# A fused attention and expert layer: third projection group in halves, gates for eight tokens at a time, second shift's load moved

**Profiler page.** One profiled execution on the slowest core, in us unless ns is written; L12 is line 12 of the kernel. 1 busy time (PEld: TensorE's weight loads), 2 busy tenths in 40 slices (PEclk: granted clock), 3 DMA queues, 4 the chain that ended last, 5 costly groups with the idle time before them and its releaser, 6 DMA issues.

```text
span 965.3 us, 16466 instructions
## 1 busy us (share of the span) xinstructions
PE 945.0 (98%) x6378; PEld 856.7 (89%) x6378; DVE 729.6 (76%) x1420; ACT 477.1 (49%) x860; POOL 126.9 (13%) x70
## 2 busy tenths in 40 slices
PE   7999999999999999999999999999999999999997
PEld 5988798899999999999999999888888888888785
DVE  5859788559999978999999985655555555686656
ACT  5453665454444544444444444455555444555454
POOL 3000000059889800000000000000000000000000
PEclk9999999999999999999999999999999999999999
DMA  9998745125666555555455555666666666966563
GB/s 349 358 408 345 312 197 218 66 71 188 181 181 189 177 175 153 155 155 157 157 159 159 154 153 178 194 192 190 193 191 194 195 197 196 361 197 191 183 190 122
DMA packets 48799, 192.63 MB, mean 200 GB/s; under 512 B 5297, under 2 KB 7505, under 8 KB 47442
## 3 DMA queue, kind: packets, MB, share of 16 engines
q1 hardware_dynamic: 48626, 191.52, 59.5%
q0 software_dynamic: 96, 0.05, 0.1%
HBM read 190.48 MB, written 1.07 MB: 198 GB/s over the span
## 4 chain that ended last, share of the span: by engine, by line
PE 87%; DVE 4%; DMA 4%; SPq 2%; ACT 1%; issue 1%; POOL 0%; ACTq 0%; DVEq 0%
PE banks L1138 23%; PE banks L1114 13%; PE banks L1118 12%; PE banks L1115 12%; PE banks L1145 12%; DMA win<-in_w_in 4%; PE banks L1129 3%; PE banks L774 2%; PE banks L794 1%; PE banks L779 1%; DVE sc_w L1257 1%; PE banks L750 1%; PE banks L1094 1%; PE banks L837 1%; PE banks L841 1%
## 5 line engine op out<-in xcount | busy, mean ns | idle before, releaser
L1550 DVE TENSOR_TENSOR lo<-raw,hi 128x1024 fp32r<-128x1024 f32 x213 | 266.8, 1253 | 157.6 <-ACT hi L650 156.2
L650 ACT ACTIVATE hi<-raw 128x1024 fp32r<-128x1024 f32 x255 | 270.5, 1061 | 170.1 <-PE banks L1145 168.6
L1114 PE MATMUL banks<-h2r,hi 128*128 128x256 f32 x1024 | 256.5, 288 | 0.0
L1115 PE MATMUL banks<-h2r,hi 128*128 128x256 f32 x1024 | 251.1, 283 | 0.0
L1138 PE MATMUL banks<-hi,wsplit 128*128 128x512 f32 x992 | 245.5, 390 | 0.5 <-DVE wsplit L1643 0.5
L1138 PEld LDWEIGHTS banks<-hi,wsplit 128*128 128x128 f32 x992 | 186.2, 188 | 39.7 <-issue 1.2
L1115 PEld LDWEIGHTS banks<-h2r,hi 128*128 128x128 f32 x1024 | 196.5, 192 | 0.0
L1114 PEld LDWEIGHTS banks<-h2r,hi 128*128 128x128 f32 x1024 | 196.1, 191 | 0.0
L456 POOL TENSOR_TENSOR lo<-raw,hi 128x1024 fp32r<-128x1024 f32 x42 | 118.7, 2841 | 204.3 <-ACT hi L650 204.0
L1118 PE MATMUL banks<-h2r,lo 128*128 128x256 f32 x1024 | 143.7, 283 | 0.2 <-POOL lo L456 0.2
L1145 PE MATMUL banks<-lo,wsplit 128*128 128x512 f32 x496 | 132.6, 389 | 0.0
(11 more groups left out here) (243 smaller groups left out, 957.3 us busy)
## 6 DMA issues: line engine op xcount, KB each, us to landing
raw<-in_u_t SPq DMA_DIRECT2D x128, 512.0 KB, 3.6
raw<-in_v_b SPq DMA_DIRECT2D x128, 512.0 KB, 3.5
wq<-in_wq SPq DMA_DIRECT2D x2, 4096.0 KB, 18.3
sh_w<-in_w_mod SPq DMA_DIRECT2D x8, 512.0 KB, 13.3
sc_w<-in_w_mod SPq DMA_DIRECT2D x8, 512.0 KB, 13.5
win<-in_w_in SPq DMA_DIRECT2D x8, 512.0 KB, 14.9
win<-in_w_in SPq DMA_DIRECT2D x1, 4096.0 KB, 21.1
sc_w<-in_w_mod SPq DMA_DIRECT2D x2, 2048.0 KB, 23.6
```

Of the source, the lines that this page charges most:

```text
L650: nc.scalar.activation(high_at(n), raw[n % RAW][:, :], ACT.Copy).then_inc(high_ready, 1)
L1114: nc.tensor.matmul(dst, w, h2r[:, 0, c, :], start=(c == 0), stop=False)
L1115: nc.tensor.matmul(dst, w, h2r[:, 1, c, :], start=False, stop=False)
L1550: nc.vector.tensor_tensor(lo_t[n % RAW][:, :], raw[n % RAW][:, :], high_at(n).bitcast(F32), ALU.subtract).then_inc(vector_low, 1)
```

**Old kernel.**

- median of 3 runs: 968.33 us (966.96 to 970.75)
- the profiled execution: 967.14 us, span 965.3 us
- TensorE busy: 945.0 us, 98%
- VectorE busy: 729.6 us, 76%
- ScalarE busy: 477.1 us, 49%
- granted TensorE clock, mean: 0.998
- HBM read: 190.48 MB, 198 GB/s over the span

**Task.**

```python
def reference(x, c, rel_bias, w_ada, b_ada, norm1_g, w_in, diff_lambda, diff_subln_g,
              w_out, norm2_g, peer_wq, peer_keys, peer_u, peer_v, final_g):
    # x (1, 256, 1024), c (1, 1024), w_ada (1, 1024, 6144), w_in (1, 1024, 3072), peer_u, peer_v (1, 16384, 1024)
    c_act = jax.nn.silu(c)
    mod = c_act @ w_ada[l] + b_ada[l]
    sh1, sc1, g1, sh2, sc2, g2 = jnp.split(mod, 6, axis=-1)
    h = rmsnorm(x, norm1_g[l]) * (1.0 + sc1[:, None]) + sh1[:, None]
    proj = h @ w_in[l]                       # q, k, v of 4 differential and 8 block-sparse heads
    ...                                      # both attentions, causal, with a relative-position bias
    mix = jnp.concatenate([d_out, m_out], axis=-1) @ w_out[l]
    x = x + g1[:, None] * mix
    h2 = rmsnorm(x, norm2_g[l]) * (1.0 + sc2[:, None]) + sh2[:, None]
    x = x + g2[:, None] * peer(h2, peer_wq[l], peer_keys[l], peer_u[l], peer_v[l])
    return rmsnorm(x, final_g)

def peer(h, wq, sub_keys, exp_u, exp_v):     # 16384 experts, 8 heads, the best 16 of each
    ...                                      # e: indices of the chosen experts, g: softmax of their scores
    act = jax.nn.gelu(jnp.einsum('td,thkd->thk', hc, exp_u[e]), approximate=False)
    return jnp.einsum('thk,thkd->td', g * act, exp_v[e])
```

**Change tried.**

- `x`'s first 128 rows are loaded ahead of the two small vectors of `c`; the load of `small_cols` is issued by GpSimd behind its constants instead of first.
- Group 11, the last one of the input projection, joins `HALVED`; its high part is made by ScalarE in unit 7 and its rest by VectorE in unit 8. In unit 1, `step_part` for group 8 stands behind the exponentials of unit 2.
- The first half of `g1`'s weights goes to the place at `R[0]` instead of `R[1]`. The place at `R[0]` is also where `sh2`'s weights go, so their load waits until the first four of the eight sums of `g1` are done.
- Gates are made for eight tokens at a time instead of four, before every second `u` block instead of every one, in two PSUM banks instead of one. The one-hot matrices have one buffer instead of two.

```diff
-HALVED = (7, 8)
+HALVED = (7, 8, 11)
-GT = 4
+GT = 8
-        g1_w = [at(f"g1_w{n}", w, [P, DC // 2, D]) for n, w in enumerate((R[1], R[4]))]
+        g1_w = [at(f"g1_w{n}", w, [P, DC // 2, D]) for n, w in enumerate((R[0], R[4]))]
-        step_high = [... for n, w in enumerate((R[3] + 4096, R[4]))]
+        step_high = [... for n, w in enumerate((R[3] + 4096, R[4], R[3] + 4096))]
-        oh2 = at("oh2", M0 + 256, [P, 2, GQ, KEYS, PT], F16)
-        keys_h = at("keys_h", M0 + 768, [P, 2, SEQ], F16)
+        oh2 = at("oh2", M0 + 512, [P, GQ, KEYS, PT], F16)
+        keys_h = at("keys_h", S0, [P, 2, SEQ], F16)
...
-            return GT * min(max(n - GATE_AT, 0), NG)
-
-        def g_bank(g):
-            return (6, 7, 2, 3)[g % 4]
+            return GT * groups_before(n)
+
+        def groups_before(n):
+            return min(max((n - GATE_AT + 1) // 2, 0), NG)
+
+        def group_at(n):
+            return n // 2 if n >= 0 and n % 2 == 0 and n // 2 < NG else None
+
+        def g_banks(g):
+            return banks[:, 2:4, :] if g % 2 else banks[:, 6:8, :]
...
+            sp.dma_start(xs[:, 0, :], x[0:P, :]).then_inc(x_in[0], 16)
             sp.dma_start(c_line[:, :], c_row).then_inc(crow_in, 16)
             sp.dma_start(ccol[:, :], c_col).then_inc(c_in, 16)
-            for t in range(TT):
-                sp.dma_start(xs[:, t, :], x[t * P:(t + 1) * P, :]).then_inc(x_in[t], 16)
+            sp.dma_start(xs[:, 1, :], x[P:2 * P, :]).then_inc(x_in[1], 16)
...
-            sp.wait_ge(group_done, HALVED[-1] + 1)
+            sp.wait_ge(group_done, HALVED[1] + 1)
             for n in range(2):
                 load("g1" + "ab"[n], g1_w[n], w_gate[0][:, n * DC // 2:(n + 1) * DC // 2, :])
...
             sp.wait_ge(sc2_read, DC // 2)
+            sp.wait_ge(ada_step, DC // 2)
             load("sh2a", sh2_full, w_mod[2])
             sp.wait_ge(acc_ready, 1)
             load("wo", full["wo"], w_out)
...
         def _(pool):
-            pool.dma_start(small_cols[:, :], cols).then_inc(small_in, 16)
             pool.dma_start(rel[:, :], rel_t).then_inc(rel_in, 16)
             ...
+            pool.dma_start(small_cols[:, :], cols).then_inc(small_in, 16)
...
             for a in range(UNITS):
-                if a == 1:
-                    step_part(1)
                 if a + 1 < UNITS:
                     exps(a + 1)
+                if a in (1, 7):
+                    step_part(1 if a == 1 else 2)
...
             def gates(g):
                 pe.wait_ge(onehot_ready, g + 1)
-                if g >= 4:
-                    pe.wait_ge(gates_out, g - 3)
+                if g >= 2:
+                    pe.wait_ge(gates_out, g - 1)
                 for k in range(GT):
+                    out = g_banks(g)[:, k // 4, k % 4 * KEYS:(k % 4 + 1) * KEYS]
                     for e in range(GP):
-                        last = nc.tensor.matmul(bank[g_bank(g)][:, k * KEYS:(k + 1) * KEYS], oh1[:, g % 2, k // PT, :, k % PT],
-                                                oh2g[:, g % 2, e, k // PT, :, k % PT], start=(e == 0), stop=(e == GP - 1))
+                        last = nc.tensor.matmul(out, oh1[:, k // PT, :, k % PT], oh2g[:, e, k // PT, :, k % PT],
+                                                start=(e == 0), stop=(e == GP - 1))
...
-                if 0 <= n - GATE_AT < NG:
-                    gates(n - GATE_AT)
+                if group_at(n - GATE_AT) is not None:
+                    gates(group_at(n - GATE_AT))
                 u_block(n)
...
-                if a in (0, 2):
-                    step_rest(a // 2)
+                if a in (0, 2, 8):
+                    step_rest((0, 2, 8).index(a))
...
             def onehots(g):
-                if g >= 2:
-                    ve.wait_ge(gates_ready, g - 1)
+                if g >= 1:
+                    ve.wait_ge(gates_ready, g)
```

More of the change, by code:

```diff
@@ L111, in hybrid_peer_layer @@
                       "win1a": [at(f"win1a_high{n}", R[3] + 6144 + 512 * n, [P, D // 2], F32R) for n in range(2)]}
-        step_high = [at(f"step_high{n}", w, [P, DC, GW], F32R) for n, w in enumerate((R[3] + 4096, R[4]))]
+        step_high = [at(f"step_high{n}", w, [P, DC, GW], F32R) for n, w in enumerate((R[3] + 4096, R[4], R[3] + 4096))]
         high_of = [at(f"high{n}", w, [P, DC, GW], F32R) for n, w in enumerate((R[3], R[3] + 2048, M0))]
@@ L169, in hybrid_peer_layer @@
         iota_t = at("iota_t", M0, [P, GQ, KEYS, PT], F16)
-        oh2 = at("oh2", M0 + 256, [P, 2, GQ, KEYS, PT], F16)
-        keys_h = at("keys_h", M0 + 768, [P, 2, SEQ], F16)
+        oh2 = at("oh2", M0 + 512, [P, GQ, KEYS, PT], F16)
+        keys_h = at("keys_h", S0, [P, 2, SEQ], F16)
         chosenT = at("chosenT", M0 + 1536, [P, 3, SEQ])
         part_h = at("part_h", M0 + 2304, [P, GP, SEQ], F16)
-        oh1 = at("oh1", M0 + 2560, [P, 2, GQ, KEYS, PT], F16)
-        oh2g = at("oh2g", M0 + 3072, [P, 2, GP, GQ, KEYS, PT], F16)
+        oh1 = at("oh1", M0 + 2560, [P, GQ, KEYS, PT], F16)
+        oh2g = at("oh2g", M0 + 3072, [P, GP, GQ, KEYS, PT], F16)
         g2b = at("g2b", G20, [P, D])
@@ L524, in step_part @@
                 sc.wait_ge(loaded[name], 16)
-                sc.wait_ge(group_done, WHOLE)
+                sc.wait_ge(group_done, HALVED[0] + 1 if n == 2 else WHOLE)
                 nc.scalar.activation(step_high[n][:, :, :], full[name][:, :, col:col + GW], ACT.Copy
@@ L674, in keep_gates @@
             def keep_gates(g):
-                n = GATE_AT + g + 1
+                n = GATE_AT + 2 * g + 1
                 sc.wait_ge(gates_used, g + 1)
                 nc.scalar.activation(act[:, n:BLOCKS, g * GT:(g + 1) * GT],
-                                     bank[g_bank(g)].rearrange("p (k j) -> p j k", k=GT)[:, n:BLOCKS, :],
+                                     g_banks(g).rearrange("p b (k j) -> p j (b k)", j=BLOCKS)[:, n:BLOCKS, :],
                                      ACT.Copy).then_inc(gates_out, 1)
@@ L696, in _ @@
                     gelu(n - 1)
-                if 0 <= n - 2 - GATE_AT < NG:
-                    keep_gates(n - 2 - GATE_AT)
+                if group_at(n - 2 - GATE_AT) is not None:
+                    keep_gates(group_at(n - 2 - GATE_AT))
                 if n == EXP_AT:
@@ L1605, in onehots @@
             def onehots(g):
-                if g >= 2:
-                    ve.wait_ge(gates_ready, g - 1)
+                if g >= 1:
+                    ve.wait_ge(gates_ready, g)
                 def rows(of):
                     return spread(of[:, g * GT:(g + 1) * GT].rearrange("p (q k) -> p q k", k=PT), 2, KEYS)
-                nc.vector.tensor_tensor(oh2[:, g % 2, :, :, :], iota_t[:, :, :, :], rows(keys_h[:, 1, :]),
+                nc.vector.tensor_tensor(oh2[:, :, :, :], iota_t[:, :, :, :], rows(keys_h[:, 1, :]),
                                         ALU.is_equal).then_inc(second_ready, 1)
-                nc.vector.tensor_tensor(oh1[:, g % 2, :, :, :], iota_t[:, :, :, :], rows(keys_h[:, 0, :]),
+                nc.vector.tensor_tensor(oh1[:, :, :, :], iota_t[:, :, :, :], rows(keys_h[:, 0, :]),
                                         ALU.is_equal)
@@ L1618, in onehots @@
                 for e in range(GP):
-                    last = nc.vector.tensor_tensor(oh2g[:, g % 2, e, :, :, :], oh2[:, g % 2, :, :, :],
-                                                   rows(part_h[:, e, :]), ALU.mult)
+                    last = nc.vector.tensor_tensor(oh2g[:, e, :, :, :], oh2[:, :, :, :], rows(part_h[:, e, :]), ALU.mult)
                 last.then_inc(onehot_ready, 1)
             def gate_acts(g):
-                n = GATE_AT + g + 1
+                n = GATE_AT + 2 * g + 1
                 ve.wait_ge(gates_ready, g + 1)
                 ve.wait_ge(act_out, n)
-                src = bank[g_bank(g)].rearrange("p (k j) -> p j k", k=GT)
+                src = g_banks(g).rearrange("p b (k j) -> p j (b k)", j=BLOCKS)
                 toks = slice(g * GT, (g + 1) * GT)
@@ L1636, in late @@
                 ve.wait_ge(act_out, n + 1)
-                ve.wait_ge(gates_out, min(n - GATE_AT, NG))
+                ve.wait_ge(gates_out, groups_before(n))
                 nc.vector.tensor_tensor(act[:, n, 0:before], gelu_out[:, n % 2, 0:before], act[:, n, 0:before], ALU.mult
@@ L1660, in _ @@
                     onehots(0)
-                if 0 < n + 1 - GATE_AT < NG:
-                    onehots(n + 1 - GATE_AT)
+                if n > GATE_AT - 2 and group_at(n + 1 - GATE_AT) not in (None, 0):
+                    onehots(group_at(n + 1 - GATE_AT))
                 if GATE_AT < n - 1 < BLOCKS:
                     late(n - 1)
-                if 0 <= n - 1 - GATE_AT < NG:
-                    gate_acts(n - 1 - GATE_AT)
+                if group_at(n - 1 - GATE_AT) is not None:
+                    gate_acts(group_at(n - 1 - GATE_AT))
                 if n + 2 < STREAM:
```

**After the run.** Change in run time: +0.55%.

| | before | changed |
|---|---|---|
| median | 967.82 us (6 runs, 966.96 to 970.75) | 972.91 us (6 runs, 971.27 to 974.06) |
| ratio to before | | 1.0055 (95% interval 1.0044 to 1.0066) |
| profiled execution | 967.14 us, span 965.3 us | 973.05 us, span 971.2 us |
| VectorE busy | 729.6 us | 718.0 us |
| granted TensorE clock, mean | 0.998 | 0.990 |

What follows compares the result with a forecast made beforehand. VectorE and then TensorE were taken to set the pace in the attention, TensorE in the gate stretch. From 968.3, plus 2.8 for the stall and minus 1.4 for the gates, gave 969.7 us, range 966.2 to 972.6.

Steps and rivals of the forecast that it cites:

- Where the late load bites: Attention: second shift's load, waiting for the first gate's fourth sum, lands near 111.3 us; VectorE stalls 3.0 us past 108.25.
- I carry plus 2.8 us to the output projection: Attention, behind VectorE's stall: of the 3.0 us delay, 2.8 us was claimed to reach the output projection.
- With almost no slack: Attention: variance of the heads and exponentials of unit 12 (112.41 us) stand behind the stall, with almost no slack claimed.
- The start: Ahead of the stall: x earlier starts loads about 0.8 us sooner; VectorE's split at 69.46 us comes another 0.9 sooner.
- Group 11 in halves: Attention, before the stall: two stretches of 3.46 us each shorten by about 0.6 us, but this is lost in the stall.
- The gates: Gate stretch, TensorE always busy: half as many changes save 32 times 0.04 to 0.05, or 1.3 to 1.6 us.

**Why the prediction missed: the stall was priced by its length, and TensorE's clock was left out.**

Forecast were 969.7 us (966.2 to 972.6) against 968.3; measured were 972.91 against 967.82, with 5.1 us lost where 1.4 were forecast. The main cause of the loss is the load of the second shift's weights, which the change makes wait for four sums of the first gate: VectorE stalls for it, TensorE runs dry, and TensorE's clock falls to half for the work behind the stall. With that one wait added, and nothing else, the kernel before took 973.18 us instead of 967.25. With the load in two pieces, of which only one waits, everything else of the change kept, the kernel took 964.23 us.

- **Where the late load bites.** The prediction said that the shift would be issued near 98.6 us, land near 111.3 and stall VectorE behind the sums of the gate. Right in kind: the trace has issue at 99.15, landing at 112.4 and a wait of 5.7 us. The size was off by about 1.2 us: the load took 13.3 us where that of a like one, 12.7, was taken, and it was issued 0.6 us later than forecast. The stall moved the first use from 108.25 to 112.46 us, 4.2 us instead of 3.0.
- **"I carry plus 2.8 us to the output projection": this is the step that failed.** It treated the stall as a pure shift of what comes behind it. The output projection came 8.03 us later (132.36 against 124.33). TensorE had no work for 5.92 us, its granted clock went from 1.00 to 0.50, that is from 2.4 to 1.2 GHz, and stayed there until about 129 us: the second half of the first gate's row (two multiplications of 512 columns) took 2.08 us in the chain against 1.12 where the clock held, a unit's transpositions 0.43 against 0.22, its scores 1.16 against 0.63. With six spare multiplications of 128x512 in the idle time the clock stayed at 1.00 and the kernel took 969.57 us instead of 972.91, although VectorE waited just as long. In that trace a first use 5.2 us late became 4.5 us at the output projection, so of the 8.0 us the delay itself is about 3.5 (4.2 less the same 0.7). The half clock is the other 4.5: from that half row to the start of the output projection it took 15.89 us, nearly all of it at half clock, and 11.35 us both with the spare multiplications and with the load in two pieces. The runs of the kernel before with the wait alone say the same: five with a mean clock of 0.991 to 0.994 took 972.17 to 974.86 us, the one whose clock held at 0.998 took 969.32.
- The Trainium skill, page "TensorE: Matmul & The Clock Gate", section "What's actually happening", says that the throttled level is the default and that activity releases it. By that rule the stall had to be asked for what it does to TensorE; this case's traces agree with it on the fall, with 1.00 before the idle time, 0.50 behind it, and 1.00 throughout where the idle time was filled. The return is less plain in them: TensorE's row was busy throughout 118 to 128 us, and the granted clock stayed at 0.50 all the while.
- **"With almost no slack" behind the stall** was nearly right: 0.2 us of slack were allowed, and 0.7 us were absorbed.
- **The start.** Loading x first and freeing the exponentials of unit 2 were forecast to give 1.7 us. With group 11 and the shift's load put back, the output projection started 0.94 us sooner than before. VectorE's split of group 8 did start 1.0 us sooner, but the loads behind x did not gain 0.8: the third weight piece was issued at 43.75 us instead of 44.21. Single traces scatter nearly as much: with the spare multiplications, which stand far behind it, that piece was issued at 44.87 us and the split started at 69.24, not at 68.47. How much of the 0.9 comes from the order of the exponentials and how much from x was not separated.
- **Group 11 in halves** was said to be gained in front of the stall and lost in it. It was lost, and may have cost more than that. With the wait alone TensorE was idle for 3.0 us and the output projection started at 130.78 us; with the whole change it was idle for 5.9 us and the start was at 132.36. No run separates the share of group 11 in these 1.6 us. Without the stall it brings little: 964.23 us with it (and a rest of the stall of 0.7 us), 964.64 us without it.
- **The gates.** Forecast were 1.3 to 1.6 us, for half as many changes between gate and stream matmuls. The spans give 2.1, and the periods agree: a group of 16 gate matmuls with its two blocks has a period of 6.73 us (568.09 to 574.82), where two blocks with eight each took 6.80 (two times 3.40); 32 times 0.07 is 2.2. The eight cost 0.48 us and sixteen cost 0.93, so the groups are cheaper inside too. VectorE kept up with one buffer: in the stretch 540 to 568 us it was busy for all 28.0 us before and for 26.4 us now.

**What to carry to other kernels.**

When a load moves behind a wait, price three things: when it lands, how long the engine that needs it stalls, and whether TensorE runs dry behind that engine. A first use 4.2 us too late put the output projection 8 us back here, because TensorE went on at half clock through work that sets the pace. If a place is shared by two tenants in part, load in pieces: only the piece that overlaps has to wait, and splitting this load turned a loss of 5 us into a gain of 3.

**What the runs showed of the hardware.**

- TensorE's clock fell in an idle time of 5.9 us (110.6 to 116.5 us), already in the window 112 to 114 us (0.56). It also fell behind one of 3.0 us (in the kernel before with the late load alone: idle 113.1 to 116.1 us, 0.79 of full speed in the window 116 to 118 us and 0.50 from 118 on), but not in every run: one run of that kernel's six kept a mean of 0.998. It held where TensorE waited for 0.9 or 1.0 us (with the load in two pieces, and with the spare multiplications).
- It came back late. In the changed kernel the profile shows TensorE busy in 100% of each window from 118 to 128 us, at 0.50, in short groups of 2 to 16 matmuls with dependences between them; it reached 1.00 only by 130 us. A busy row is no sign of a full clock: the row of the granted clock has to be read beside it.
- A load of 4,096 KB issued with nothing else in flight took 12.7 to 13.7 us to land, one of 2,048 KB 8.3 us. In each case another load was issued before it landed, 5.6 us before in the changed kernel and 0.6 us before with 2,048 KB. Between the two sizes lie about 5 us, so halving the load saved 5 and not 6.6 us; how much of the rest is a fixed cost was not measured.
